# The 32 sample tokens leave the dense expert products: gathered rows of u and v, dots and sums on VectorE

### What is the reference?

```python
D_MODEL = 1024; PEER_HEADS = 8; N_KEYS = 128; N_EXPERTS = N_KEYS * N_KEYS; PEER_TOPK = 16
...
def block(hb):
    T = hb.shape[0]
    q = (hb @ wq).reshape(T, PEER_HEADS, 2, PEER_DK // 2)
    s = jnp.einsum('thpc,hpkc->thpk', q, keys).astype(jnp.float32)
    v1, i1 = lax.top_k(s[:, :, 0], PEER_TOPK)
    v2, i2 = lax.top_k(s[:, :, 1], PEER_TOPK)
    comb = (v1[..., :, None] + v2[..., None, :]).reshape(T, PEER_HEADS, PEER_TOPK * PEER_TOPK)
    vals, sel = lax.top_k(comb, PEER_TOPK)
    e1 = jnp.take_along_axis(i1, sel // PEER_TOPK, axis=-1)
    e2 = jnp.take_along_axis(i2, sel % PEER_TOPK, axis=-1)
    eid = e1 * N_KEYS + e2
    gate = jax.nn.softmax(vals, axis=-1)
    act = jax.nn.gelu(jnp.einsum('thkd,td->thk', u[eid], hb).astype(jnp.float32), approximate=False)
    w = (gate * act).astype(hb.dtype)
    return jnp.einsum('thk,thkd->td', w, v[eid])
```

### What was edited?

The dense products cover only the 256 prompt tokens; the three products, GELU, the spill, the weighting and the gate table shrink from 288 to 256 columns, and turns go from 72 to 64 per layer. The 32 sample tokens have 8 heads x 16 picks = 128 picks each; the kernel holds them as 128 partitions (a group of heads and a token) by 32 picks. GpSimd gathers, for each of the 32 picks, one row of 4 KB per partition (512 KB in all) out of `u_rows`, a second copy of u by rows, and later out of v. VectorE multiplies each gathered row of u with the token's activations and sums it (`dot`), 32 times per layer, within the top-k search, which now takes the samples first; the pace of the search goes from 2130 to 2700 ns. In the second product VectorE adds each gathered row of v, scaled, to `sample_out` (`add_row`), one after every second block of 64 blocks. TensorE spreads the samples' activations over the partitions (32 small products) and sums the partitions of a token at the end (8 small products). Semaphores of the low parts are split in two.

```diff
-TOKENS = T // (EXP // RING - LATE)
-PER = TOKENS // 4
-TURNS = T // 4
+PER = 6
+TOKENS = 4 * PER
+TURNS = T_PROMPT // 4
+FULL = LATE + TURNS // PER
+PICKS = 32
+U_SLOTS, V_SLOTS = 10, 4
+DOT_AT = [16 + 7 * j // 4 for j in range(PICKS)]
+U_ROW_AT = [b - 5 for b in DOT_AT]
+V_ROW_AT = (96, 100, 104)
+V_GROUPS = 8
...
-        gates = big[:].rearrange("p (e t) -> p e t", t=T)
+        gates = big[:, 0:N_KEYS * T_PROMPT].rearrange("p (e t) -> p e t", t=T_PROMPT)
+        h_rep = r3.take(D_MODEL)
+        u_row = [r3.take(D_MODEL) for _ in range(U_SLOTS)]
+        assert r3.at <= N_KEYS * T_PROMPT
+        r5 = Region(N_KEYS * T_PROMPT)
+        sample_out = r5.take(D_MODEL)
+        v_row = [r5.take(D_MODEL) for _ in range(V_SLOTS - 1)] + [oh[:, 0, :]]
...
-                    sp.dma_start(act_spill[i * 4 + s], acts[:, s, :]).then_inc(act_stored[s], 16)
+                    sp.dma_start(act_spill[i * 4 + s], acts[:, s, 0:T_PROMPT]).then_inc(act_stored[s], 16)
...
+            def gather(row, table, j, landed):
+
+                pool.indirect_dma_start(row, None, table.rearrange("l a b d -> (l a b) d"),
+                                        bass.IndirectOffsetOnAxis(ap=row_of[:, j:j + 1], axis=0)).then_inc(landed, 16)
...
-                    with pool.Fori(1, ADA // RING) as g:
+                    for g in (1, 2):
                         next_half(g, 0)
                         next_half(g, 1)
+                first = SPLIT[f"u{l}"]
+                for e in range(EXP):
+                    pool.wait_ge(high_ready, 2 * (first + e) + 2)
+                    if l == 0 and e < 8 * OCTETS and e % 4 == 0:
+                        next_half(e // 8 + 3, e // 4 % 2)
+                    if e == U_ROW_AT[0]:
+                        pool.wait_ge(rows_known, l + 1)
+                    for j in range(PICKS):
+                        if U_ROW_AT[j] == e:
+                            if j >= U_SLOTS:
+                                pool.wait_ge(dot_made, PICKS * l + j - U_SLOTS + 1)
+                            gather(u_row[j % U_SLOTS], t["u_rows"], j, u_landed[j % U_SLOTS])
+                    if e in V_ROW_AT:
+                        j = V_ROW_AT.index(e)
+                        gather(v_row[j], t["peer_v"], j, v_landed[j])
+                pool.wait_ge(hot_free, TURNS * (l + 1) + 2)
+                gather(v_row[V_SLOTS - 1], t["peer_v"], V_SLOTS - 1, v_landed[V_SLOTS - 1])
                 pool.wait_ge(half_done, 2 * (SPLIT[f"v{l}"] + KC + 1))
                 pool.dma_start(x, x_spill).then_inc(x_back, 16)
+                for j in range(V_SLOTS, PICKS):
+                    pool.wait_ge(out_added, PICKS * l + j - V_SLOTS + 1)
+                    gather(v_row[j % V_SLOTS], t["peer_v"], j, v_landed[j % V_SLOTS])
...
-                    act.activation(acts[:, s, :], ps[:, s % 2, 0:T], ACT.Gelu).then_inc(gelu_ready, 1)
+                    act.activation(acts[:, s, 0:T_PROMPT], ps[:, s % 2, 0:T_PROMPT], ACT.Gelu).then_inc(gelu_ready, 1)
...
+                act.activation(dots[:], dots[:], ACT.Gelu).then_inc(exped, 1)
...
+                section(act, name, lambda i, s: expert_in(i, s, AFTER[s]), groups=(LATE, FULL))
+                section(act, name, lambda i, s: expert_in(i, s, [g for g in AFTER[s] if g < TURNS % PER]), groups=(FULL, FULL + 1))
+                section(act, name, expert_in, groups=(FULL + 1, EXP // RING))
...
-                fed, owed = [0], [0]
-                pace = 2130
+                fed, owed, dotted = [0], [0], [0]
+                pace = 2700
+
+                def dot(j):
+
+                    dve.wait_ge(u_landed[j % U_SLOTS], 16 * (j // U_SLOTS + 1 + l * len(range(j % U_SLOTS, PICKS, U_SLOTS))))
+                    dve.tensor_tensor_reduce(u_row[j % U_SLOTS], u_row[j % U_SLOTS], h_rep, 1.0, 0.0, ALU.mult, ALU.add,
+                                             dots[:, j:j + 1]).then_inc(dot_made, 1)
 
                 def feed():
 
                     split_low(f"u{l}", fed[0] // 4, fed[0] % 4)
                     fed[0] += 1
+                    while dotted[0] < PICKS and DOT_AT[dotted[0]] <= fed[0]:
+                        dot(dotted[0])
+                        owed[0] += 1150
+                        dotted[0] += 1
 
                 def spend(ns):
...
+                for part in range(2):
+                    ins = dve.tensor_copy(h_rep[:, HALF * part:HALF * part + HALF], product())
+                    ins.then_inc(glue_free, 1)
+                    spend(680)
...
-                for c in range(3):
+                for c in (2, 0, 1):
...
+                    if c == 2:
+                        link(dve.scalar_tensor_tensor(out=last[:, 0:n], in0=pick_of[c][:, 1, :], scalar=float(N_KEYS), in1=pick_of[c][:, 0, :],
+                                                      op0=ALU.mult, op1=ALU.add))
+                        dve.tensor_scalar(row_of[:], last[:, 0:n], float(l * N_KEYS * N_KEYS), None, ALU.add).then_inc(rows_known, 1)
+                        assert fed[0] < DOT_AT[0], fed[0]
+                assert fed[0] <= 4 * (LATE - 2), fed[0]
+                while fed[0] < 4 * (LATE - 2):
+                    feed()
+                assert dotted[0] == PICKS
+                dve.wait_ge(dot_made, PICKS * (l + 1))
                 dve.sem_inc(topk_done, 1)
-                while fed[0] % 4:
-                    feed()
-                assert fed[0] <= 4 * (LATE - 2), fed[0]
-                return fed[0] // 4
...
+                link(dve.tensor_tensor(sample_w[:], dots[:], pick_of[2][:, 2, :], ALU.mult))
...
-                group = topk(l)
-                only_split(u, groups=(group, LATE - 2))
+                topk(l)
...
-                for s in range(3):
+                for s in range(2):
...
                         if g < PER:
-                            one_hots(l, i, g)
-                        elif not (isinstance(i, int) and i == EXP // RING - 1):
+                            if not isinstance(i, int) or PER * (i - LATE) + g < TURNS:
+                                one_hots(l, i, g)
+                        elif not isinstance(i, int):
                             one_hots(l, i + 1, g - PER)
-                section(dve, u, expert_in, groups=(LATE, EXP // RING))
+                section(dve, u, expert_in, groups=(LATE, FULL))
+                for i in range(FULL, EXP // RING):
+                    for s in range(RING):
+                        expert_in(i, s)
...
-                    dve.tensor_tensor(acts[:, s, :], acts[:, s, :], gates[:, bass.ds(i * 4 + s, 1), :].rearrange("p a t -> p (a t)"),
+                    dve.tensor_tensor(acts[:, s, 0:T_PROMPT], acts[:, s, 0:T_PROMPT], gates[:, bass.ds(i * 4 + s, 1), :].rearrange("p a t -> p (a t)"),
...
+                def add_row(o, q):
+
+                    dve.wait_ge(v_landed[q], o * 16 + (16 * (PICKS // V_SLOTS * l + 1) - 8 * V_GROUPS))
+                    dve.wait_ge(out_added, o * 4 + (PICKS * l + q - 2 * V_GROUPS))
+                    dve.scalar_tensor_tensor(out=sample_out, in0=v_row[q], scalar=sample_w[:, bass.ds(o * 4 + (q - 2 * V_GROUPS), 1)], in1=sample_out,
+                                             op0=ALU.mult, op1=ALU.add).then_inc(out_added, 1)
+
+                section(dve, v, expert_out, groups=(0, V_GROUPS))
+                link(dve.memset(sample_out, 0.0))
+                with dve.Fori(V_GROUPS // 2, V_GROUPS // 2 + PICKS // V_SLOTS) as o:
+                    for n in range(8):
+                        expert_out(o * 2 + n // 4, n % 4)
+                        if n % 2:
+                            add_row(o, n // 2)
+                section(dve, v, expert_out, groups=(V_GROUPS + 2 * PICKS // V_SLOTS, EXP // RING))
...
-                            pe.wait_ge(low_ready, i * 8 + (2 * (SPLIT[name] + s) + (2 if turned else n // 4 + 1)))
-                        ins = three(ps[:, s % 2, 0:T], s % 2, slice(k * P, k * P + P), src[:, 0, k, :], src[:, 1, k, :],
+                            pe.wait_ge(low_ready[k // 4], i * 4 + (SPLIT[name] + s + 1))
+                        ins = three(ps[:, s % 2, 0:width], s % 2, slice(k * P, k * P + P), src[:, 0, k, 0:width], src[:, 1, k, 0:width],
...
+                for part in range(2):
+                    s = bank()
+                    for k in range(4):
+                        for g in range(4):
+                            ins = pe.matmul(s[GROUP * g:GROUP * g + GROUP, k * P:k * P + P], h[:, 4 * part + k, T_PROMPT:T], ident[:],
+                                            start=True, stop=True, skip_group_check=True)
+                    ins.then_inc(glue_full, 1)
+                step = linear_step(f"u{l}", hs, read=gelu_ready, read_before=EXP * l, width=T_PROMPT)
                 if l == 0:
...
+                        if isinstance(i, int) and PER * (i - LATE) + g >= TURNS:
+                            continue
...
-                        ins = three(ps[:, k, 0:T], s % 2, slice(k * P, k * P + P), hs[:, 0, s % 2, :], hs[:, 1, s % 2, :],
```

(109 more changed lines are left out.)

### What does the profiler show before the change?

How to read it: one execution, slowest core, us unless ns; L and a number is a source line. 1 busy time by engine, 2 the same in 40 slices (tenths; PEclk the granted TensorE clock), 3 DMA queues, 4 the chain that set the end, 5 groups by cost and what they waited for, 6 DMA issues and landing times.

```text
span 2480.7 us, 57000 instructions
## 1 busy us (share of the span) xinstructions
PE 2373.3 (96%) x18924; PEld 2265.9 (91%) x18924; DVE 1725.5 (70%) x4068; ACT 1218.6 (49%) x2418; POOL 77.3 (3%) x121
## 2 busy tenths in 40 slices
PE   6998999999999999999898788999999999999998
PEld 4877999999999999999798567999999999999997
DVE  3547478786888666666747655588878886666666
ACT  3324444445555555545465433455555554555454
POOL 2001000000000000000000110000000000000000
PEclk8989999999999999999999568999999999999999
DMA  8746578887555766666544124477765557666664
GB/s 323 256 153 227 189 221 254 263 262 203 153 157 158 230 214 209 214 209 214 163 144 128 52 88 144 142 212 210 205 204 158 156 155 230 213 209 213 209 213 128
DMA packets 182037, 476.52 MB, mean 192 GB/s; under 512 B 20273, under 2 KB 85985, under 8 KB 180801
## 3 DMA queue, kind: packets, MB, share of 16 engines
q1 hardware_dynamic: 165888, 410.20, 55.2%
q0 software_dynamic: 16064, 65.23, 7.4%
HBM read 426.95 MB, written 48.40 MB: 192 GB/s over the span
## 4 chain that ended last, share of the span: by engine, by line
PE 90%; DVE 6%; ACT 1%; DMA 1%; issue 1%; SPq 0%; DVEq 0%; ACTq 0%
PE ps L1474 27%; PE ps L1476 26%; PE ps L1475 26%; PE ps L1847 4%; DMA big<-in_ada_w 1%; PE ps L1520 1%; PE ps L1536 1%; PE ps L1758 1%; PE ps L1742 1%; PE ps L1809 1%; DVE spl L817 1%; DVE big L856 0%; DVE big L854 0%; DVE hs L872 0%; PE ps L1571 0%
## 5 line engine op out<-in xcount | busy, mean ns | idle before, releaser
L1474 PE MATMUL ps<-hs,spl 128*128 128x288 f32 x4960 | 1491.5, 301 | 50.7 <-DVE hs L872 33.1
L1475 PE MATMUL ps<-hs,spl 128*128 128x288 f32 x4960 | 1471.0, 297 | 0.0
L1476 PE MATMUL ps<-hs,spl 128*128 128x288 f32 x4960 | 1469.3, 296 | 0.0
L817 DVE TENSOR_TENSOR spl<-raw,spl 128x512 fp32r<-128x512 f32 x1240 | 838.3, 689 | 551.3 <-ACT spl L496 533.9
L496 ACT ACTIVATE spl<-raw 128x512 fp32r<-128x512 f32 x1240 | 776.5, 630 | 785.0 <-PE ps L1476 784.9
L1474 PEld LDWEIGHTS ps<-hs,spl 128*128 128x128 f32 x4960 | 938.7, 189 | 86.2 <-issue 55.9
L1476 PEld LDWEIGHTS ps<-hs,spl 128*128 128x128 f32 x4960 | 940.9, 190 | 0.0
L1475 PEld LDWEIGHTS ps<-hs,spl 128*128 128x128 f32 x4960 | 940.6, 190 | 0.2
L613 ACT ACTIVATE acts<-ps 128x288 f32<-128x288 f32 x256 | 105.4, 412 | 209.5 <-PE ps L1476 209.3
L1362 DVE TENSOR_TENSOR oh<-rstd,choice 128x512 bf16<-128x512 bf16 x432 | 156.7, 418 | 0.0
L1397 DVE TENSOR_TENSOR acts<-acts,big 128x288 f32<-128x288 f32 x256 | 115.4, 451 | 5.2 <-ACT big L617 5.2
(11 more groups left out here) (253 smaller groups left out, 1181.3 us busy)
## 6 DMA issues: line engine op xcount, KB each, us to landing
raw<-in_peer_u SPq DMA_DIRECT2D x256, 512.0 KB, 4.0
raw<-in_peer_v SPq DMA_DIRECT2D x256, 512.0 KB, 3.6
act_spill<-acts SPq DMA_DIRECT2D x256, 144.0 KB, 3.8
acts<-act_spill SPq DMA_DIRECT2D x256, 144.0 KB, 3.2
oh<-in_ada_w POOLq DMA_DIRECT2D x48, 512.0 KB, 6.5
big<-in_ada_w POOLq DMA_DIRECT2D x8, 2048.0 KB, 10.4
raw<-in_peer_wq SPq DMA_DIRECT2D x32, 512.0 KB, 3.6
raw<-in_hg_w_in SPq DMA_DIRECT2D x32, 512.0 KB, 3.6
```

The lines of the kernel that those rows point to most:

```text
L817: dve.tensor_tensor(spl[:, slot % 2, 1, cols], raw[:, slot, cols], spl[:, slot % 2, 0, cols].bitcast(F32), ALU.subtract).then_inc(low_read ...
L1474: pe.matmul(out, spl[:, slot, 0, cols], high, start=start, stop=False, skip_group_check=True)
L1475: pe.matmul(out, spl[:, slot, 0, cols], low, start=False, stop=False, skip_group_check=True)
L1476: return pe.matmul(out, spl[:, slot, 1, cols], high, start=False, stop=stop, skip_group_check=True)
```

### How long did it take before?

| | before |
|---|---|
| median of 3 runs | 2481.97 us (2481.66 to 2490.35) |
| profiled execution, span | 2480.7 us |
| TensorE busy | 2373.3 us (96%) |
| VectorE busy | 1725.5 us (70%) |
| ScalarE busy | 1218.6 us (49%) |
| GpSimd busy | 77.3 us (3%) |
| DMA | 476.52 MB, mean 192 GB/s |
| matmuls of the three products, share of the chain that ended last | 27%, 26%, 26% |

### Faster or slower?

The kernel now needs 5.0% less time.

The changed kernel takes 2360.98 us (median of 4 runs, 2358.09 to 2364.97), against 2485.27 us for the kernel before in the same comparison. The ratio is 0.9502, with a 95% interval of 0.948 to 0.9524: about 124 us or 5% faster.

A forecast was written before the change was run, and what follows sets the result against it. TensorE was taken to set the pace in all expert stages, with VectorE becoming the limit in the top-k stretch. 2482 - 176 + 53 + 8 + 13 + 14 = 2394 us, with 2345 to 2445 holding it 8 times in 10.

The forecast's parts named there:

- 13.3 ns less per matmul: Both expert products: 256 instead of 288 columns save 13.3 ns on each of 12,288 matmuls, 164 us.
- 8 turns fewer: Expert stages, each layer: 8 fewer one-hot turns, sixteen in all, save about 12 matmuls of 64 ns each, 12 us.
- the ideal gain: Both layers: narrower matmuls (164 us) and fewer one-hot turns (12 us) save 176 us before anything is given back.
- the dots would make VectorE the limit: Top-k stretch: dots and two copies make VectorE pace it, losing about 40 us in layer 1, 13 in layer 0.
- VectorE's 3.5 us per block: Layer 1's top-k stretch: 2.8 us per block already busy, plus 40 us over some 64 blocks, makes 3.5 us.
- The row sums in the second product: Half of the second product: adding rows fills VectorE, 2.8 us per block against 2.84; about 8 us lost.
- The 32 small products: TensorE: 32 products of 128 columns at about 0.2 us, a quarter of 709 ns, cost 13 us over both layers.
- The gathers' traffic: DMA: gathered rows ask about 317 GB/s in the second product, 347 in layer 0's top-k; 14 us taken.
- the straight line: DMA: shares 0.68 at 208 GB/s and 0.87 at 264, taken as linear, mean saturation near 305 GB/s.
- Four charges: Given back: 53 us for VectorE in top-k, 8 for row sums, 13 for small products, 14 for DMA.

### Why was the prediction mostly right, and where its terms missed?

**The main cause.** The kernel is 124 us faster because each matmul of the two expert products streams 256 instead of 288 columns where TensorE sets the pace: one starts every 119.3 ns instead of 132.5. With the matmuls alone set back to 288 columns the changed kernel took 2498.81 instead of 2360.98 us, 137.8 us more, and 0.5% more than the kernel before. This was forecast: 13.3 ns less per matmul were expected, 13.2 came. The two steps themselves, expected at 131.6 and 118 ns, were each about 1 ns low, because the count of a 40 us window, 304, takes in matmuls that began before it; the difference hardly feels that. The Trainium skill, "TensorE: Matmul & The Clock Gate", section on the back-to-back issue gap, gives N / 2.4 + 2.5 ns for an isolated gap at full clock: 122.5 and 109.2 ns. Both measured steps are 10 ns above that; the difference between the two is 13.3 ns by the page and 13.2 here.

**The second product.** 41 us per layer were forecast for the columns, a quarter of the 164 us for both products in both layers; setting the columns back gave 40.0. The stage as a whole, from the first weighting to the last, went from 400.7 to 363.2 us in layer 0, 37.5 less. Its start became slower: VectorE's weighting waited three times, 8.9 us in all over both layers, for activations to come back from DRAM, which it did not before, and TensorE then waited for VectorE 4.2 and 5.4 us where it had waited 2.4. These are TensorE's waits at the start of layer 1's second product, before and after:

```profile
PE ps L1474 <- DVE hs L1401: 2.4, 1, 2.4
PE ps L1558 <- DVE hs L1469: 5.4, 1, 5.4
```

The 2.5 us between 40.0 and 37.5 are also lost with 288 columns (403.2 against 400.7 us), and without gathers the stage is no shorter (364.9 us), so neither the columns nor the gathers make them. That this wait makes them fits its size and is not shown, and what makes the wait was not tried.

**The gate stage.** 8 turns fewer and 48 narrower blocks were to bring 6 + 15 us per layer. The sum, 21, is what was measured, but by the run at 288 columns it is 4.4 for the turns (with the smaller evictions) and 16.9 for the columns: two small misses cancelled.

**The top-k stage.** The prediction said that the dots would make VectorE the limit there and eat 40 us of the ideal gain in layer 1 and 13 in layer 0. The mechanism was right. With the dots shortened to 64 elements the kernel took 2331.48 us, 29.5 less, while without any gather, at the same VectorE work, it took 2360.42, the same. Before, VectorE was busy for 34.6 of 40 us in layer 1's stretch, which leaves some 34 us over the stage of 252 us, and 32 dots of 1218 ns are 39 us: more than the slack. Afterwards it is busy for 39.9 of 40 us, and TensorE has 301 matmuls in 40 us where 337 would fit. In layer 0 TensorE has the next layer's conditioning products besides, so VectorE had 31.1 of 40 us busy and room for most of the dots.

The sizes were too high: against the ideal gain of 25.6 us per stage, 33.4 us were lost in layer 1 and 6.5 in layer 0, 40 in place of 53. The mis-sized term is VectorE's 3.5 us per block. It was added up from 2.8 us and 40 us over 64 blocks, which is 3.4; with 3.4 the same working gives 36 and 6 us. The trace after agrees with 3.4: from 1560 to 1740 us it has 1278 matmuls, 53 blocks at 3.38 us, with VectorE full. The first row shows this; the second is a stretch before the first dot of the layer, at 1566.2 us:

```profile
1560.00:1740.00 180.00, 161.94 (x1278) 153.95 (x1277) 178.87 (x536) 97.87 (x174) 36.71 (x30) 1.00 0.86 283
1540.00:1560.00 20.00, 18.08 (x145) 17.52 (x146) 19.73 (x70) 11.56 (x20) 2.09 (x3) 1.00 0.78 246
```

So not all of the loss is the dots'. With them shortened, layer 1's stage was 237.9 us, 22 less, and still 12 over its ideal of 226.3; and in the second row VectorE is full and TensorE has 145 matmuls, where 170 would fit, without any dot. The search and the low parts alone can hold up the faster TensorE. The change also moved the pace of the search from 2130 to 2700 ns, so that more search work stands between two low parts. No run set it back, and what share of the 12 us it has stays open.

**The row sums in the second product.** The prediction called VectorE full there (2.8 of 2.84 us per block) and took off 8 us. It was not: VectorE was busy for 35.15 of 40 us, 2.5 us per block, and TensorE had 337 matmuls in 40 us with and without the sums. The failed step added mean durations. Seven sums raised the busy time by 35.15 - 28.70 = 6.45 us in 40, 0.92 us for each and not the 1.28 us of its own record, because records of neighbouring instructions overlap. Here the next instruction starts 1.20 us after the sum:

```profile
960.53 1.28 DVE L1491 SCALAR_TENSOR_TENSOR big<-oh,sample_w,big 128x1024 f32<-128x1024 f32 x1
961.73 1.28 DVE L868 TENSOR_TENSOR spl<-raw,spl 128x512 fp32r<-128x512 f32 x2
```

The busy time of a window, divided by its blocks, was the number to build on.

**The 32 small products.** 13 us were charged, a quarter of the 709 ns of a product four times as wide, for each. The trace after has this row for layer 1's 32 products (two records each):

```profile
L1904 PE MATMUL ps<-ident,big x64: 272/273/297, 1513.2 to 1515.3; 128*32 128x128 f32 x64
```

All start within 2.1 us, and in layer 0 as well, so they cost 2 us per layer, 4 in all, though one record is 273 ns long. The duration of a matmul was taken for its step, although the kernel before already showed that the two differ.

**The gathers' traffic.** 14 us were charged because the DMA share, extended in a straight line, came to saturation near 305 GB/s. The trace shows 374 GB/s in layer 0's top-k stretch at a share of 1.00, and taking all gathers away moved the time by 0.6 us, less than the spread of the runs. The failed step is the straight line: 0.68 at 208 GB/s is not 0.68 of a limit of 305.

Four charges were thus too high, all on the same side, by 13 + 8 + 9 + 14 = 44 us. Against that stand the unforeseen start of the second product, 5 us, and the kernel before itself, 2485 instead of 2482 us in this comparison. The remaining 3 us were not assigned. That is how 2394 was said and 2361 came.

### What carries over to other kernels?

Work taken from the engine that sets the pace pays by its step in a steady stretch, here 13.2 ns per matmul, and only in the stages where that engine still sets the pace afterwards. Before moving work to another engine, take that engine's busy time stage by stage: shortening each of the 32 dots by 1 us gave back 5 us in the layer where VectorE had been idle for 9 of 40 us, and 22 in the one with 5.4. Build such sums on the busy time of windows and on start-to-start times, because records of single instructions overlap on VectorE and on TensorE.

### What did the runs show of the hardware?

The gathers cost the kernel no time that shows: without them it took 2360.42 us instead of 2360.98. 512 KB in 128 rows of 4 KB took 6.4 to 7.7 us from issue to landing (median), with 1291 to 1407 ns on GpSimd for each. The weight blocks beside them landed in 4.3 and 4.1 us, against 4.0 and 3.6 before, and that cost no time either.

```profile
L454 POOL DMA_INDIRECT big<-in_peer_v,row_of x48 | 67.5, 1407 | 581.4 <-DVE big L1491 313.5
L454 POOL DMA_INDIRECT big<-in_u_rows,row_of x64 | 82.6, 1291 | 303.1 <-ACT spl L544 169.9
...
raw<-in_peer_u SPq DMA_DIRECT2D x256, 512.0 KB, 4.3
raw<-in_peer_v SPq DMA_DIRECT2D x256, 512.0 KB, 4.1
...
oh<-in_ada_w POOLq DMA_DIRECT2D x48, 512.0 KB, 6.4
...
big<-in_u_rows,row_of POOLq DMA_INDIRECT x64, 7.7
big<-in_peer_v,row_of POOLq DMA_INDIRECT x48, 6.4
```

A DMA share of 0.85 to 1.00 was no sign of a limit: at 1.00 the rings carried 374 GB/s, at 0.93 they carried 319, and without the gathers the stages ran no faster at 0.85 (layer 0's top-k), 0.69 (layer 1's) and 0.73 (second product). The Trainium skill, "DMA: Bandwidth & Descriptors", in its section on the anatomy of one DMA, fits a transfer issued from GpSimd at 2.0 us plus bytes over 436 GB/s, which by estimate is 3.2 us for 512 KB; the gathers here, beside the weight stream, took 2.0 to 2.4 times that. The gathering alone does not explain that: plain loads of 512 KB that GpSimd issued took 6.4 us too.
